# Sample attention of a hybrid decoder step: the first sequence's rows requested behind the last gate product, the last values in spare key buffers, the projection's first half tile split early

## The chip, the cores and the metric

One Trainium2 chip, one of its cores. The metric is the device time of one execution in microseconds, the median of several runs. Engines are named TensorE (PE in the profile), VectorE (DVE), ScalarE (ACT), GpSimd (POOL) and SyncE (SP); SyncE and GpSimd issue nearly all transfers here, each on a queue of its own, and both queues are worked off by the same 16 DMA engines.

## What is computed

One decoder layer for a prompt of 256 tokens and for 8 sampled sequences of 8 tokens each, all in float32 with weights shared. What matters here is the sampled sequences' attention over 2048 cached positions and a window of 512, followed by the attention projection:

```python
def nsa_sample(q, kv, cw, cache, page_table, win):
    past = cache[page_table].reshape(DB, past_len, N_KV_KINDS, N_KV_HEADS, HEAD_DIM)
    full = jnp.concatenate([past, kv_rows.astype(past.dtype)], axis=1)
    o_cmp, o_slc = nsa_global(q, full[:, :, 0], full[:, :, 1], full[:, :, 2], full[:, :, 3], q_pos, cw, False)
    wk = jnp.concatenate([win, jnp.stack([k_win, v_win], axis=2)], axis=1)
    o_win = local_attend(q, wk[:, :, 0], wk[:, :, 1], (diff >= 0) & (diff < WINDOW))
...
    o_attn = (g[:, :, 0] * o_cmp + g[:, :, 1] * o_slc + g[:, :, 2] * o_win).reshape(B, S, N_HEADS * HEAD_DIM)
    mixed = (jax.nn.sigmoid(m_attn) * (o_attn @ lw['w_attn_proj'])
             + jax.nn.sigmoid(m_conv) * (z @ lw['w_conv_proj']))
```

The cache lies in pages of 128 positions, 16 pages for a sequence; a page's selected keys, or its selected values, are 128 rows of 512 numbers (0.262 MB).

## The kernel before, in words

The whole layer is one program with the order of each engine written out by hand; semaphores tie the engines together. Ahead of the place in question stand the dense products of the input projection. The last of them is the attention gate (`T_MA`, 16 tiles of 128 output columns), and between its half tiles TensorE works the prompt's attention in 32 units (`unit_pe`); three more unit steps follow the last tile. Semaphores that the change uses: `s_chunk` counts half tiles multiplied (`2 * T_WA` is the last gate product), `s_sc` the units whose scores are done, `s_oev` the units stored, `s_kall` the copy of the new keys, `s_sel` 1 the start of the sample stage.

**The sample attention** (`sample_steps`) is a pipeline of 10 steps; a step works three sequences a, b, n at different depths. For n it turns the key rows (`keys_turn`, TensorE L1663) of four chunks of four pages, and of the window, from `krow[0..3]` and `krow[4 + par]`, and makes scores. For b it turns the probabilities and weighs value chunks 0 to 2 (`weigh_chunk`, L1690) from `vrow[0..2]`. For a it weighs chunk 3 and, in `weigh_rest`, the window's values from `vrow[4]`. Step 0 has only n = 0, step 8 only a = 6 and b = 7, step 9 only a = 7. A step begins with the products of the compressed keys `kc_s` (L1723).

**SyncE's queue** holds the keys (`keys_load`, L593, and `window_load`, L597). Chunk c of sequence b waits until TensorE has turned chunk c of sequence b - 1 (`s_ktr`, 20 for a sequence). The first sequence's chunks 0 to 2 are requested during the gate products, chunk 3 and the window behind `s_oev` 32, that is, when the prompt's last unit is stored. At the end it asks for the projection's first weight panel (L623) and then, behind a list of waits, for the gates and the convolution branch (`ga`, `mx`), and, when the last sample output is stored (`s_so`), for weight panel 2 (L557).

**GpSimd's queue** holds the stores of the gate tiles (`gate_store`, L773), then the compressed tiles (`compressed_keys`, L798, and `compressed_values`, L801) and the values (`values`, L827, L831 to L833). Each page needs its number read from memory first (L821). Chunk c of sequence b waits until chunk c of sequence b - 1 is weighed (`s_spv`, 5 for a sequence), and so does the window.

**The projection** (`T_WA`, 16 tiles) needs its operand `qo` split into a high and a low part (`act_hi` by ScalarE L1202, `act_lo` by VectorE L2454, in four groups of four row tiles), and each half tile of its weights split likewise (`hi`, L996, and `lo`, L2030). The first half tile of TensorE waits for two of the operand's groups.

Of the kernel before, what the change touches and what calls it, by code (L numbers as in the profile page):

```python
# [29 lines left out]
P = 128  # L30
# [75 lines left out]
def build_step(nc, A):  # L106
    ctx = ExitStack()
    with ctx:
# [153 lines left out]
        vrow = [at(f"vrow{i}", [P, 4, KVW], o) for i, o in enumerate((A_S, A_X, A_S + 8192, A_S + 16384, A_KV + 10240))]  # L262
        k_new_all = at("k_new_all", [P, 16, NSM], A_X + 24576)
        S_s = at("S_s", [P, PAST + NSTEP], A_RING + 24576)
        W_s = at("W_s", [P, WIN + NSTEP], A_RING + 24576 + 8224)
        C_s = at("C_s", [P, P], A_RING + 24576 + 8224 + 2080)
        PTs = at("PTs", [P, 20, P], A_RING + 35392)
        PTn = at("PTn", [NSTEP, 2, P], A_RING + 45632)
        PTcs = [at("PTcs0", [NC_S, P], A_RING + 46656), at("PTcs1", [NC_S, P], A_KV + 26624)]
        kc_s = [at("kc_s0", [P, NKV, NC_S], A_KV + 8192), at("kc_s1", [P, NKV, NC_S], A_RING + 47168)]  # L270
        vc_s = at("vc_s", [NC_S, 2, NKV, P], A_RING + 51232)
# [3 lines left out]
        vnew = [at("vnew0", [NSTEP, 2, KVW], A_M + 1024), at("vnew1", [NSTEP, 2, KVW], A_RING + 20480)]  # L275
# [151 lines left out]
        s_new = sem("new_rows_copied")  # L427
        s_vn = [sem(f"new_values_loaded{i}") for i in range(2)]
# [73 lines left out]
        def _(sp):  # L502
# [165 lines left out]
        def _(pool):  # L668
# [140 lines left out]
            pool.wait_ge(s_oev, NU)  # L809
# [6 lines left out]

            def values(b, par, more):

                for c in range(4):
                    for pg in range(4):  # L820
                        page = pool.value_load(page_ids[0:1, ds(b * NPAGE + 4 * c + pg, 1)], min_val=0, max_val=A["cache_nsa_kv"].shape[1] - 1)  # L821
                        if pg == 0:
                            pool.wait_ge(s_spv, b * 5 + c - 4 + 2 * CREDIT)
                            pool.sem_inc(s_pass[2], 1)
                            if c == 0 and more:
                                compressed(b + 1, 1 - par)
                        pool.dma_start(vrow[c][:, pg, :],  # L827
                                       cache[ds(page, 1), :, 3, :].rearrange("a p n -> p (a n)")).then_inc(s_vd[c], 16)
# [1772 lines left out]
```

## Time and profile before

| | |
|---|---|
| median of 3 runs | 3131.28 us (3129.73 to 3133.81) |
| the profiled execution's own time | 3132.91 us |
| its span in the trace | 3131.3 us |
| mean granted TensorE clock | 0.988 |
| TensorE, matmul busy | 3035.7 us (97%) |
| VectorE busy | 1529.2 us (49%) |
| ScalarE busy | 1189.6 us (38%) |
| moved by DMA | 624.26 MB, 199 GB/s over the span |
| sample attention | about 1713 to 1961 us |

A share over the whole span is a mean over stages with different limits. The DMA share can read a little over 1, as packets of several queues overlap on an engine. Times within the span are counted from its start.

### The profile page before, as it was taken

What the parts mean: (1) busy time and instruction counts of PE and PEld (TensorE: products, weight loads), DVE (VectorE), ACT (ScalarE), POOL (GpSimd) and SP (SyncE); (2) the same over time, 40 slices, a digit from 0 to 9 for tenths busy, and PEclk for the clock granted to TensorE, in tenths of its full rate; (3) what the DMA queues carried; (4) which work ended last, traced back from release to release, by engine and by line L of the source; (5) the groups of instructions that cost most, each with busy time, mean ns of one, the idle gap of its engine ahead of it and who ended that gap; (6) DMA issues with size and microseconds to landing.
All of it is one profiled execution on the core that took longest, in us unless ns stands there. A gap on an engine that the chain in (4) does not pass through costs nothing.

```text
span 3131.3 us, 59002 instructions
## 1 busy us (share of the span) xinstructions
PE 3035.7 (97%) x22466; PEld 2822.7 (90%) x22466; DVE 1529.2 (49%) x2673; ACT 1189.6 (38%) x1824; POOL 440.2 (14%) x584
## 2 busy tenths in 40 slices
PE   7999999999999999999999888999899999999998
PEld 6787877899999999999998566899899999999998
DVE  5333335454553433333575666555544444444454
ACT  5333334232232333333675343333433332433443
POOL 5444442000100010000100333000000000000000
PEclk9999999999999999999999999999999999999999
DMA  8766665677887886655432999655354544445442
GB/s 271 260 190 203 208 196 176 216 233 245 277 281 252 277 262 215 223 165 165 137 108 68 375 376 337 224 173 158 113 161 136 157 143 153 144 151 155 141 154 96
DMA packets 430271, 624.26 MB, mean 199 GB/s; under 512 B 14791, under 2 KB 358792, under 8 KB 428960
## 3 DMA queue, kind: packets, MB, share of 16 engines
q1 hardware_dynamic: 373058, 411.16, 41.2%
q0 software_dynamic: 56208, 210.81, 20.1%
q8 instruction: 96, 1.57, 0.2%
q10 hardware_dynamic: 864, 0.34, 0.0%
q14 instruction: 45, 0.37, 0.0%
HBM read 603.52 MB, written 35.25 MB: 204 GB/s over the span
## 4 chain that ended last, share of the span: by engine, by line
PE 91%; DMA 4%; SPq 2%; DVE 1%; issue 1%; ACT 0%; POOL 0%; POOLq 0%; ACTq 0%; DVEq 0%
PE bank L1478 22%; PE bank L1480 22%; PE bank L1479 22%; PE bank L1403 4%; PE bank L1401 4%; PE bank L1402 4%; PE bank L1344 3%; DMA sb_krow<-in_cache_nsa_kv 2%; PE bank L1432 2%; PE bank L1663 1%; PE bank L1365 1%; DMA sb_krow<-in_state_win_kv 1%; PE bank L1623 1%; DMA sb_raw<-in_w_in 1%; SPq L593 1%
## 5 line engine op out<-in xcount | busy, mean ns | idle before, releaser
L2030 DVE TENSOR_TENSOR sb_w_lo<-sb_raw,sb_w_hi 128x1024 fp32r<-128x1024 f32 x592 | 723.8, 1224 | 662.9 <-ACT sb_w_hi L996 642.1
L1478 PE MATMUL bank<-sb_act_hi,sb_w_hi 128*128 128x320 f32 x3200 | 1001.5, 313 | 15.5 <-DVE sb_w_lo L2030 8.5
L1480 PE MATMUL bank<-sb_act_lo,sb_w_hi 128*128 128x320 f32 x3200 | 991.1, 310 | 0.0
L1479 PE MATMUL bank<-sb_act_hi,sb_w_lo 128*128 128x320 f32 x3200 | 991.0, 310 | 0.0
L996 ACT ACTIVATE sb_w_hi<-sb_raw 128x1024 fp32r<-128x1024 f32 x592 | 623.7, 1055 | 856.0 <-PE bank L1480 826.8
L1478 PEld LDWEIGHTS bank<-sb_act_hi,sb_w_hi 128*128 128x128 f32 x3200 | 603.4, 189 | 28.9 <-issue 18.2
L1479 PEld LDWEIGHTS bank<-sb_act_hi,sb_w_lo 128*128 128x128 f32 x3200 | 603.5, 189 | 0.0
L1480 PEld LDWEIGHTS bank<-sb_act_lo,sb_w_hi 128*128 128x128 f32 x3200 | 602.8, 188 | 0.0
L1974 DVE TENSOR_TENSOR sb_keyT_lo<-bank,sb_keyT_hi 128x512 fp32r<-128x512 f32 x256 | 176.7, 691 | 296.5 <-ACT sb_keyT_hi L937 296.1
L1478 PE MATMUL bank<-sb_hid_hi,sb_w_hi 128*128 128x320 f32 x1024 | 317.5, 310 | 0.0
L1480 PE MATMUL bank<-sb_hid_lo,sb_w_hi 128*128 128x320 f32 x1024 | 316.4, 309 | 0.0
L1479 PE MATMUL bank<-sb_hid_hi,sb_w_lo 128*128 128x320 f32 x1024 | 316.4, 309 | 0.0
L697 POOL DMA_INDIRECT sb_chunks<-in_cache_nsa_kv,sb_rows_of x256 | 246.6, 963 | 269.4 <-PE bank L1344 206.8
L937 ACT ACTIVATE sb_keyT_hi<-bank 128x512 fp32r<-128x512 f32 x256 | 153.5, 600 | 307.6 <-PE bank L1344 307.5
L1401 PE MATMUL bank<-sb_keyT_hi,sb_w_hi 128*128 128x512 f32 x512 | 223.2, 436 | 0.8 <-ACT sb_sq_start L885 0.7
L1403 PE MATMUL bank<-sb_keyT_lo,sb_w_hi 128*128 128x512 f32 x512 | 202.4, 395 | 0.0
L1402 PE MATMUL bank<-sb_keyT_hi,sb_w_lo 128*128 128x512 f32 x512 | 201.9, 394 | 0.0
L1479 PEld LDWEIGHTS bank<-sb_hid_hi,sb_w_lo 128*128 128x128 f32 x1024 | 192.3, 188 | 0.0
L1478 PEld LDWEIGHTS bank<-sb_hid_hi,sb_w_hi 128*128 128x128 f32 x1024 | 192.3, 188 | 0.0
L1480 PEld LDWEIGHTS bank<-sb_hid_lo,sb_w_hi 128*128 128x128 f32 x1024 | 192.2, 188 | 0.0
L1344 PEld LDWEIGHTS bank<-sb_ident,sb_chunks 128*128 128x128 f32 x1024 | 126.9, 142 | 38.9 <-issue 9.7
L1344 PE MATMUL bank<-sb_ident,sb_chunks 128*128 128x128 f32 x1024 | 155.9, 276 | 0.8 <-DMA sb_chunks<-in_cache_nsa_kv,sb_rows_of 0.8
(386 smaller groups left out, 3319.8 us busy)
## 6 DMA issues: line engine op xcount, KB each, us to landing
sb_raw<-in_w_mlp SPq DMA_DIRECT2D x64, 2048.0 KB, 9.1
sb_raw<-in_w_in SPq DMA_DIRECT2D x60, 2048.0 KB, 8.5
sb_ada_half<-in_w_ada POOLq DMA_DIRECT2D x64, 1024.0 KB, 7.9
sb_ada_raw<-in_w_ada SPq DMA_DIRECT2D x16, 2048.0 KB, 16.8
sb_krow<-in_cache_nsa_kv SPq DMA_DIRECT2D x128, 256.0 KB, 12.1
sb_vrow<-in_cache_nsa_kv POOLq DMA_DIRECT2D x128, 256.0 KB, 6.6
sb_raw<-in_w_conv_proj SPq DMA_DIRECT2D x8, 2048.0 KB, 8.7
sb_raw<-in_w_attn_proj SPq DMA_DIRECT2D x8, 2048.0 KB, 8.8
```

The source lines that it names most:

```text
L697: pool.indirect_dma_start(out=chunks[:, r, :], out_offset=None, in_=rows_in, in_offset=bass.IndirectOffsetOnAxis(ap=rows_of[:, b, kind, r: ...
L937: act.activation(keyT_hi[:, k % 4, 0:KVW], bank[k % 4][:, :], ACT.Copy).then_inc(s_kt_hi, 1)
L996: act.activation(w_hi[:, (2 * t + ch) % 4], raw[:, (t // 2) % 2, CH * ch:CH * ch + CH, P * (t % 2):P * (t % 2) + P], ACT.Copy).then_inc(s_ ...
L1344: last = tr(bank[k % 4][:, P * h:P * h + P], chunks[:, k % CSTR, P * h:P * h + P], ident[:, :])
L1401: mm(hout, w1_hi[kind][:, w, :], k_hi, start=(w == 0), stop=False)
L1402: mm(hout, w1_lo[kind][:, w, :], k_hi, start=False, stop=False)
L1403: last = mm(hout, w1_hi[kind][:, w, :], k_lo, start=False, stop=(w == CLEN - 1))
L1478: mm(out, w_hi[:, buf, k, :], x_hi[:, kk, :], start=(kk == 0), stop=False)
L1479: mm(out, w_lo[:, buf, k, :], x_hi[:, kk, :], start=False, stop=False)
L1480: last = mm(out, w_hi[:, buf, k, :], x_lo[:, kk, :], start=False, stop=(kk == KT - 1))
L1974: V.tensor_tensor(keyT_lo[:, k % 4, 0:KVW], bank[k % 4][:, :], keyT_hi[:, k % 4, 0:KVW].bitcast(F32), ALU.subtract).then_inc(s_kt_ev, 1)
L2030: V.tensor_tensor(w_lo[:, buf], raw[:, (t // 2) % 2, CH * ch:CH * ch + CH, P * (t % 2):P * (t % 2) + P], w_hi[:, buf].bitcast(F32), ALU.su ...
```

## The change

Three edits, with new places in memory so that they are free of conflicts.

- **First sequence.** SyncE's chunk 3 waits for the last gate product (`s_chunk`) and no longer for the last unit's store; its window waits for the last unit's scores (`s_sc`) and the copy of the new keys. GpSimd asks for value chunks 0 and 3 behind the last gate product, for the window's values behind the last scores, and for chunks 1 and 2 behind the last unit's store; the compressed tiles of sequence 1 move behind all of them. `krow[3]` and `vrow[2]` exchange halves of their regions so that what comes early lies where the gate products' operands were.
- **Last sequence.** `last_values` asks for chunk 3 and the window values of sequence 7 into `krow[0]` and `krow[4]`, as soon as the first of these is turned, ahead of chunks 0 to 2. They have semaphores of their own (`s_vlast`). SyncE asks for `ga` and `mx` when chunk 2 is weighed (it was chunk 1, and the landing of chunk 3 and the window).
- **Projection.** ScalarE's and VectorE's parts of weight half tile 0 move ahead of the last sequence's mixing, and TensorE waits for one operand group at a time (`groups=(5, 6, 7, 8)`).

```diff
-        krow = [at(f"krow{i}", [P, 4, KVW], o) for i, o in enumerate((A_KV, A_RING, A_RING + 8192, A_X + 8192, A_KV + 18432, A_X + 28672))]
+        krow = [at(f"krow{i}", [P, 4, KVW], o) for i, o in enumerate((A_KV, A_RING, A_RING + 8192, A_S + 8192, A_KV + 18432, A_X + 28672))]
...
-            sp.wait_ge(s_oev, NU)
+            sp.wait_ge(s_chunk, 2 * T_WA + CREDIT)
             keys_load(0, 3)
+            sp.wait_ge(s_sc, NU)
+            sp.wait_ge(s_kall, 1)
             window_load(0, 0)
             sp.wait_ge(s_sel, 1)
...
-            sp.wait_ge(s_spv, 5 * (NB - 1) + 2 + 2 * CREDIT)
-            sp.wait_ge(s_vd[3], 64 * NB)
-            sp.wait_ge(s_vd[4], 16 * NB)
+            sp.wait_ge(s_spv, 5 * (NB - 1) + 3 + 2 * CREDIT)
+            sp.wait_ge(s_vlast[0], 64)
+            sp.wait_ge(s_vlast[1], 16)
...
-            pool.wait_ge(s_oev, NU)
             pool.wait_ge(s_chunk, 2 * T_WA + CREDIT)
             pool.wait_ge(s_kall, 1)
...
+            def last_values(b, par):
+
+                pool.wait_ge(s_ktr, 20 * b + 4 + 2 * CREDIT)
+                value_pages(b, 3, krow[0], s_vlast[0])
+                window_values(b, krow[4], s_vlast[1])
+                for c in range(3):
+                    pool.wait_ge(s_spv, b * 5 + c - 4 + 2 * CREDIT)
+                    pool.sem_inc(s_pass[2], 1)
+                    value_pages(b, c, vrow[c], s_vd[c])
+                new_values(b, par)
+
+            value_pages(0, 0, vrow[0], s_vd[0])
+            value_pages(0, 3, vrow[3], s_vd[3])
+            pool.wait_ge(s_sc, NU)
+            window_values(0, vrow[4], s_vd[4])
             compressed_values(0, 0)
+            pool.wait_ge(s_oev, NU)
+            value_pages(0, 1, vrow[1], s_vd[1])
+            value_pages(0, 2, vrow[2], s_vd[2])
             pool.wait_ge(s_rowdma[2], 16 * (3 + 2 + NB))
-            values(0, 0, True)
+            new_values(0, 0)
+            compressed(1, 1)
             values(1, 1, True)
...
-            values(NB - 1, 1, False)
+            last_values(NB - 1, 1)
...
+            hi(0, 4, T_WA, 0)
             act.wait_ge(s_spv, 5 * NB + 2 * CREDIT)
             act.wait_ge(s_so, NB + CREDIT)
             for g in range(4):
-                if g >= 2:
-                    hi(0, 4, T_WA, g - 2)
+                if g == 2:
+                    hi(0, 4, T_WA, 1)
...
-            dense_pe(T_WA, 16, act_hi, act_lo, (s_ev_d, ED_WA), groups=(6, 8))
+            dense_pe(T_WA, 16, act_hi, act_lo, (s_ev_d, ED_WA), groups=(5, 6, 7, 8))
...
+                lo(0, 4, T_WA, 0)
                 sample_dve(NB - 1, None, None, 1, False)
```

`value_pages`, `new_values` and `window_values` are the three parts of the old `values`, each with the buffer and the semaphore as arguments; `hi` and `lo` are unchanged.

How it moves the instructions. GpSimd, behind the gate tiles, before the change (`vrow` are the value buffers, `kc_s` and `vc_s` the compressed tiles):

```order
L773 DMA scratch_attn_gate<-sb_ga_st 128x320 x16
L801 DMA sb_vc_s<-scratch_vc 127x512
L821 TENSOR_LOAD sb_page_ids
L821 ISA x2
L798 DMA sb_kc_s_176<-scratch_kc 128x508
```

and with it:

```order
L776 DMA scratch_attn_gate<-sb_ga_st 128x320 x16
L822 TENSOR_LOAD sb_page_ids
L822 ISA x2
L823 ISA
L823 DMA sb_vrow_162<-in_cache_nsa_kv 128x512
...
L823 DMA sb_vrow_165<-in_cache_nsa_kv 128x512
L830 DMA sb_vrow_166<-in_state_win_kv 128x4x512
L804 DMA sb_vc_s<-scratch_vc 127x512
```

The first value pages now stand directly behind the gate tiles, eight of them ahead of the window and the compressed values, and the compressed keys of sequence 1 have moved behind eight more pages.

GpSimd at its end, the last requests of sequence 7 before the change (with buffer numbers):

```order
L827 DMA sb_vrow3_165<-in_cache_nsa_kv 128x512
L831 DMA sb_vnew1_183<-res_kv_sample 8x512
L832 DMA sb_vnew1_183<-res_win_sample 8x512
L833 DMA sb_vrow4_166<-in_state_win_kv 128x4x512
L846 DMA sb_x1_80<-scratch_x 128x5120
```

and with it, from the last page of chunk 3 to the end:

```order
L823 DMA sb_krow0_155<-in_cache_nsa_kv 128x512
L830 DMA sb_krow4_159<-in_state_win_kv 128x4x512
...
L823 DMA sb_vrow2_164<-in_cache_nsa_kv 128x512
L826 DMA sb_vnew1_183<-res_kv_sample 8x512
L827 DMA sb_vnew1_183<-res_win_sample 8x512
L875 DMA sb_x1_80<-scratch_x 128x5120
```

Chunk 3 and the window now lie in key buffers and come first; chunk 2 is the last large request.

VectorE at the projection's entry, before (`os_row` is the mixed output of the last sequence):

```order
L2422 TENSOR_TENSOR sb_og<-sb_st_194,sb_gate_s 128x3
L2370 TENSOR_SCALAR sb_os_row<-bank,sb_og 128x128
L2373 SCALAR_TENSOR_TENSOR sb_os_row<-bank,sb_og,sb_os_row 128x128 x2
L2386 TENSOR_SCALAR sb_qo<-bank 128x16x8
L2454 TENSOR_TENSOR sb_act_lo<-sb_qo,sb_act_hi 128x1280 x2
L2030 TENSOR_TENSOR sb_w_lo<-sb_raw,sb_w_hi 128x1024
```

and with it:

```order
L2458 TENSOR_TENSOR sb_og<-sb_st_194,sb_gate_s 128x3
L2066 TENSOR_TENSOR sb_w_lo<-sb_raw,sb_w_hi 128x1024
L2406 TENSOR_SCALAR sb_os_row<-bank,sb_og 128x128
L2409 SCALAR_TENSOR_TENSOR sb_os_row<-bank,sb_og,sb_os_row 128x128 x2
L2422 TENSOR_SCALAR sb_qo<-bank 128x16x8
L2491 TENSOR_TENSOR sb_act_lo<-sb_qo,sb_act_hi 128x1280 x2
```

The low part of weight half tile 0 has moved from behind two groups of the operand to ahead of the last mixing; ScalarE's high copy moves the same way.

## Rows read from the trace of the kernel before

**Rows 1.** Stretches: us; busy us of PE, PEld, DVE, ACT, POOL; clock; DMA share; GB/s.
```profile
1700.00:1720.00 20.00, 15.66 (x107) 13.31 (x106) 9.09 (x29) 6.71 (x14) 3.80 (x7) 0.74 0.26 80
1720.00:1940.00 220.00, 186.69 (x2500) 136.85 (x2504) 141.78 (x379) 87.05 (x193) 82.58 (x151) 0.95 1.04 375
```

**Rows 2.** Timeline of TensorE, the steps: start, us, line, what, [idle before <-releaser].
```profile
1736.51 0.39 PE L1723 MATMUL bank<-sb_kc_s,sb_q_s 128*32 128x127 f32 x8
...
1744.35 2.90 PE L1663 MATMUL bank<-sb_ident,sb_krow 128*128 128x128 f32 x16 [4.15 <-DMA sb_krow<-in_cache_nsa_kv]
...
1764.45 0.42 PE L1723 MATMUL bank<-sb_kc_s,sb_q_s 128*32 128x127 f32 x8
...
1789.47 0.42 PE L1723 MATMUL bank<-sb_kc_s,sb_q_s 128*32 128x127 f32 x8 [0.24 <-DVE sb_knew L2292]
...
1799.21 1.11 PE L1663 MATMUL bank<-sb_ident,sb_krow 128*128 128x128 f32 x4 [6.07 <-DMA sb_krow<-in_cache_nsa_kv]
...
1940.60 1.06 PE L1690 MATMUL bank<-sb_vrow,sb_PTs 128*32 128x128 f32 x32
```

**Rows 3.** Timeline of SyncE's queue, its two places.
```profile
1714.07 3.66 SPq L593 DMA_DIRECT2D sb_krow<-in_cache_nsa_kv  x4
...
1961.39 28.71 SPq L557 DMA_DIRECT2D sb_raw<-in_w_attn_proj  x3
```

**Rows 4.** Timeline of GpSimd's queue at the start and the end.
```profile
1707.05 0.54 POOL L773 DMA_DIRECT2D scratch_attn_gate<-sb_ga_st  x1 [11.44 <-ACT sb_ga_st L1139]
...
1717.64 0.54 POOL L827 DMA_DIRECT2D sb_vrow<-in_cache_nsa_kv  x1 [0.62 <-issue]
...
1754.37 0.55 POOL L798 DMA_DIRECT2D sb_kc_s<-scratch_kc  x1 [17.34 <-PE bank L1690]
...
1925.24 0.55 POOL L827 DMA_DIRECT2D sb_vrow<-in_cache_nsa_kv  x1 [5.22 <-PE bank L1690]
```

**Rows 5.** Timeline of TensorE, the last gate product.
```profile
1701.00 0.31 PE L1480 MATMUL bank<-sb_act_lo,sb_w_hi 128*128 128x320 f32 x1
```

**Rows 6.** Timeline of TensorE, the last two steps and the projection's first product.
```profile
1952.27 1.08 PE L1690 MATMUL bank<-sb_vrow,sb_PTs 128*32 128x128 f32 x32 [1.06 <-DMA sb_vrow<-in_cache_nsa_kv]
...
1956.75 1.91 PE L1690 MATMUL bank<-sb_vrow,sb_PTs 128*32 128x128 f32 x32 [3.05 <-DMA sb_vrow<-in_state_win_kv]
...
1966.84 0.64 PE L1478 MATMUL bank<-sb_act_hi,sb_w_hi 128*128 128x320 f32 x1 [5.81 <-DVE sb_w_lo L2030]
```

**Rows 7.** DMA by queue, 1920 to 1930; then issues: KB each, us to landing.
```profile
q0 software_dynamic: 741, 2.42, 64.5%
q1 hardware_dynamic: 841, 1.35, 38.6%
...
sb_kc_s<-scratch_kc POOLq DMA_DIRECT2D x1, 254.0 KB, 11.0
...
sb_krow<-in_state_win_kv SPq DMA_DIRECT2D x1, 1024.0 KB, 27.7
sb_vrow<-in_state_win_kv POOLq DMA_DIRECT2D x1, 1024.0 KB, 12.1
```

**Rows 8.** Timelines of ScalarE and VectorE at the projection's entry.
```profile
1959.38 0.35 DVE L2370 TENSOR_SCALAR sb_os_row<-bank,sb_og 128x128 f32<-128x128 f32 x1 [8.26 <-PE bank L1690]
...
1961.46 2.43 ACT L1202 ACTIVATE sb_act_hi<-sb_qo 128x1280 fp32r<-128x1280 f32 x2 [10.84 <-DVE sb_qo L2386]
1962.76 2.90 DVE L2454 TENSOR_TENSOR sb_act_lo<-sb_qo,sb_act_hi 128x1280 fp32r<-128x1280 f32 x2 [1.40 <-ACT sb_act_hi L1202]
...
1978.58 1.06 ACT L996 ACTIVATE sb_w_hi<-sb_raw 128x1024 fp32r<-128x1024 f32 x1 [8.59 <-DMA sb_raw<-in_w_attn_proj]
1979.67 1.23 DVE L2030 TENSOR_TENSOR sb_w_lo<-sb_raw,sb_w_hi 128x1024 fp32r<-128x1024 f32 x1 [6.68 <-ACT sb_w_hi L996]
```

**Rows 9.** Stretches of 10 us at the projection's start, columns as in rows 1.
```profile
1960.00:1970.00 10.00, 3.63 (x13) 3.34 (x14) 8.00 (x9) 8.54 (x8) 0.00 (x0) 0.50 1.03 433
1970.00:1980.00 10.00, 10.00 (x68) 10.00 (x68) 3.32 (x4) 1.06 (x1) 0.00 (x0) 0.98 1.06 351
```

More of the change, by code:

```diff
@@ L258, in build_step @@
         A_S = A_HI
-        krow = [at(f"krow{i}", [P, 4, KVW], o) for i, o in enumerate((A_KV, A_RING, A_RING + 8192, A_X + 8192, A_KV + 18432, A_X + 28672))]
+        krow = [at(f"krow{i}", [P, 4, KVW], o) for i, o in enumerate((A_KV, A_RING, A_RING + 8192, A_S + 8192, A_KV + 18432, A_X + 28672))]
         kT = at("kT", [P, 2, NKV, 512], A_S + 24576)
-        vrow = [at(f"vrow{i}", [P, 4, KVW], o) for i, o in enumerate((A_S, A_X, A_S + 8192, A_S + 16384, A_KV + 10240))]
+        vrow = [at(f"vrow{i}", [P, 4, KVW], o) for i, o in enumerate((A_S, A_X, A_X + 8192, A_S + 16384, A_KV + 10240))]
         k_new_all = at("k_new_all", [P, 16, NSM], A_X + 24576)
[L264 to L271, printed above, removed]
+        S_s = at("S_s", [P, PAST + NSTEP], A_RING + 23104)
+        W_s = at("W_s", [P, WIN + NSTEP], A_RING + 16384)
+        C_s = at("C_s", [P, P], A_RING + 16384 + 2080)
+        PTs = at("PTs", [P, 20, P], A_RING + 36864)
+        PTn = at("PTn", [NSTEP, 2, P], A_RING + 47104)
+        PTcs = [at("PTcs0", [NC_S, P], A_RING + 48128), at("PTcs1", [NC_S, P], A_KV + 26624)]
+        kc_s = [at("kc_s0", [P, NKV, NC_S], A_KV + 8192), at("kc_s1", [P, NKV, NC_S], A_X + 22528)]
+        vc_s = at("vc_s", [NC_S, 2, NKV, P], A_RING + 53248)
         A_M = A_RING + 55328
@@ L815, in compressed, with value_pages, new_values @@
                 compressed_values(b, par)
+            def value_pages(b, c, place, done):
+                for pg in range(4):
+                    page = pool.value_load(page_ids[0:1, ds(b * NPAGE + 4 * c + pg, 1)], min_val=0, max_val=A["cache_nsa_kv"].shape[1] - 1)
+                    pool.dma_start(place[:, pg, :], cache[ds(page, 1), :, 3, :].rearrange("a p n -> p (a n)")).then_inc(done, 16)
+            def new_values(b, par):
+                pool.dma_start(vnew[par][:, 0, :], A["out_kv_sample"][0, ds(b, 1), :, 3].rearrange("a s h d -> (a s) (h d)")).then_inc(s_vn[par], 16)
+                pool.dma_start(vnew[par][:, 1, :], A["out_win_sample"][0, ds(b, 1), WIN - NSTEP:WIN, 1].rearrange("a s h d -> (a s) (h d)")).then_inc(s_vn[par], 16)
@@ L817, in values, with window_values @@
+            def window_values(b, place, done):
+                pool.dma_start(place[:, :, :], win[ds(b, 1), :, :, 1, :].rearrange("a p c n -> p (a c) n")).then_inc(done, 16)
             def values(b, par, more):
                 for c in range(4):
[L820 to L828, printed above, removed]
+                    pool.wait_ge(s_spv, b * 5 + c - 4 + 2 * CREDIT)
+                    pool.sem_inc(s_pass[2], 1)
+                    if c == 0 and more:
+                        compressed(b + 1, 1 - par)
+                    value_pages(b, c, vrow[c], s_vd[c])
@@ new lines, in values @@
+                window_values(b, vrow[4], s_vd[4])
+            def last_values(b, par):
[3 more added lines that the diff above has]
+                for c in range(3):
+                    pool.wait_ge(s_spv, b * 5 + c - 4 + 2 * CREDIT)
+                    pool.sem_inc(s_pass[2], 1)
+                    value_pages(b, c, vrow[c], s_vd[c])
+                new_values(b, par)
@@ L1697, in weigh_chunk @@
                         pe.wait_ge(s_ktev[c % 2], prob_banks_before(q, c, drained) + 1 + CREDIT)
-                        pe.wait_ge(s_vd[c], q * 64 + 64)
-                    last = weigh(1, PTs[:, 4 * c + k, :], vrow[c][:, k, :], c == 0 and k == 0, False)
+                        if drained and c == 3:
+                            pe.wait_ge(s_vlast[0], 64)
+                        else:
+                            pe.wait_ge(s_vd[c], q * 64 + 64)
+                    last = weigh(1, PTs[:, 4 * c + k, :], (krow[0] if drained and c == 3 else vrow[c])[:, k, :], c == 0 and k == 0, False)
                     if k == 3:
@@ L2449, in _ @@
             for g in range(4):
-                if g >= 2:
-                    lo(0, 4, T_WA, g - 2)
+                if g == 2:
+                    lo(0, 4, T_WA, 1)
                 dve.wait_ge(s_z, 20 + g + 1)
```

13 lines of the change are left out of this document (7 added, 6 removed).

## The prediction

> **What bounds the kernel now.** The page's busy shares name TensorE, but they average stages with different limits, so I read the table of stretches first. Before 1720 us the DMA engines moved 80 GB/s and were 26% busy; from 1720 to 1940 they moved 375 GB/s at a busy share of 1.04, the highest in the table, while TensorE did only 186.7 of 220 us [rows 1]. The middle stretch is the sample attention, and it is bound by bytes. A sequence brings 16 key pages and 16 value pages of 0.262 MB, two windows of 1.05 MB and two compressed tiles of 0.26 MB: 11.0 MB, 29.3 us at 375 GB/s. TensorE's steps ran from 1736.51 (step 1) to 1940.60 (step 8), 204.1 us for seven, or 29.2 each, while step 2 (1764.45 to 1789.47), which waited for no transfer, took 25.0 [rows 2]. Other steps stopped for keys, 4.15 us at 1744.35 and 6.07 at 1799.21 [rows 2]. So a byte moved before 1720 is worth its time at 375 GB/s, as long as something remains requested afterwards, and TensorE could follow at 25 us a step.
>
> At the stage's start, SyncE asks for the first sequence's last key chunk only at 1714.07, and for the window behind it [rows 3]; GpSimd's queue sends its last gate tile at 1707.05 and its second value page at 1717.64 [rows 4]. The last gate product started at 1701.00 [rows 5]. The DMA engines have nothing from there to 1714 but that one gate tile.
>
> At its end, TensorE waits 1.06 us for the eighth sequence's chunk 3 and 3.05 us for its window values [rows 6], because GpSimd may overwrite their buffers only after the seventh sequence used them. Then the projection waits 5.81 us for its operands [rows 6].
>
> **Term 1, the early start.** Now SyncE sends four key pages from 1701.3 and the window at about 1706. GpSimd begins at 1707.8, and at 1.16 us a page (0.62 idle and 0.54 of issue, [rows 4]) its eight pages are out by 1717.1, and the window values at once after. By 1720 that is 2.1 MB from SyncE, about 3.1 MB delivered from GpSimd and some 0.4 MB of the second sequence's keys: 5.6 MB, against 1.6 before (80 GB/s over 20 us). The lead is 4.0 MB, 10.7 us at 375 GB/s.
>
> Part of it is lost. GpSimd has nothing to ask for until the first value chunk is weighed (it sat idle 17.34 us before 1754.37, [rows 4]); that weighing moves little, to about 1751. SyncE alone sends four pages, 1.05 MB, in 3.66 us [rows 3], at most 287 GB/s, and only as TensorE frees buffers. Up to 1751 everything that may be asked for is: 13.4 MB for sequence 0's rest and sequence 1's keys, and ten pages of sequence 2's keys, 2.6 MB, together 16.0; the engines could move 5.6 + 11.6 = 17.2. The hole is 1.2 MB or 3.3 us. Bounds: 0 (the backlog lasts) and 6 us (half of the lead). Lead kept: 10.7 - 3.3 = **7.4 us**.
>
> A new wait stands in the same place: the compressed keys of sequence 1 leave GpSimd behind 16 pages and a window, near 1730, where before they went ahead of the first page. One such load landed 11.0 us after issue [rows 7], with a full queue ahead of it; with two thirds of that here, step 1 starts near 1737, about as before. That costs nothing as long as the bytes bound: step 1 without its 4.15 us wait [rows 2] takes 23.8 us, step 2 25.0, so TensorE is at the second key chunk of step 3 near 1789.5 (3.7 us into it), and that chunk's bytes arrive at 1799.2 - 7.4 = 1791.8. The DMA engines still arrive last.
>
> **Term 2, the last values asked for early.** Chunk 3 and the window values of the eighth sequence, 2.1 MB, go to two key buffers already turned. GpSimd sat idle 5.22 us before 1925.24, after the seventh sequence's requests [rows 4], and now fills that gap. The gain: the waits of 1.06 and 3.05 us go, and with them the slow last products: 32 of one form took 1.91 us after the wait and 1.08 before it [rows 6], 0.8 us, and the eight behind them some 0.2 more in proportion. The cost: those bytes move ahead of the last key window, which landed 27.7 us after its request, near 1936 [rows 7]. Strictly ahead, that is 2.1 MB / 375 = 5.6 us; at the other end nothing, as GpSimd's queue was busy anyway until 1931 (the window values sent just before that gap took 12.1 us to landing, [rows 7]). From 1920 to 1930 GpSimd's queue moved 2.42 MB and SyncE's 1.35: SyncE's never stopped [rows 7]. I take 1.0 us, nearer the lower end, since only 1931 to 1936 is contested. The Trainium skill (DMA: Bandwidth & Descriptors, section Queues, rings and completion order) says each engine takes turns between the queues that have work, a packet from each; by that rule the cost stays low, and if requests were served in order of issue it would be the 5.6. The rows agree with the turns. Chunks 0 to 2 stand behind the 2.1 MB too; chunk 2 was weighed without a wait, 2.1 us before the 1952.27 of chunk 3 [rows 6], so its reserve is small, and I charge 1.0, between nothing and the 4.1 us of waits that went. Term 2 without the window's delay: 1.06 + 3.05 + 1.0 - 1.0 = **4.1 us**; the delay takes **1.0** back.
>
> **Term 3, the projection's entry.** The high copy and the low part of weight half tile 0 move ahead of the last sequence's mixing, where ScalarE and VectorE are idle (10.84 us before 1961.46 and 8.26 us before 1959.38, [rows 8]); that cover hides both, and without it they would cost what such a copy and such a low part take, 1.06 + 1.23 us [rows 8]. The panel they read is asked for already when the eighth sequence's third key chunk is turned (L623), and no copy waited for it. The first product now needs one group of the operand: VectorE's first group ends 1.45 us after 1962.76, so 1964.3 against 1966.84, 2.5 us. What is late next is panel 2: asked for when the last sample output is stored (1961.39, [rows 3]), behind 5.2 MB of gates, and split from 1978.58; its low part ends at 1980.9 [rows 8]. TensorE started at 1966.84 and makes 48 products a tile, at 68 in 10 us [rows 9] 7.1 us, and its first ones ran at a granted clock of 0.50 [rows 9], some 1.5 us more; so it reached tile 2 near 1982.4, with 1.5 us in hand. Starting 2.5 us earlier, it waits 1.0. The gates' load moves with the last chunk, so its lead on panel 2 (4.5 us) stays. Term 3: 2.5 - 1.0 = **1.5 us**, bounds 0.5 and 2.5.
>
> **The new places in memory** move no work. The added semaphores cost one wait each on queues that would wait there anyway: nothing.
>
> **Sum**: 7.4 - 1.0 + 4.1 + 1.5 = 12.0 us. Against the profiled execution's own 3132.9 that gives 3120.9; this execution lies 1.6 us over the median of the three runs, so the median to expect is **3119.3**. Everything after the projection is bound by TensorE and shifts as it is. A difference under 0.2% (6.3 us) can't be told from none here.
>
> **The rivals.**
> *TensorE, not bytes, keeps the first steps.* GpSimd's crowded queue delivers the compressed keys late: requested at 1730 and landed after the full 11.0 us [rows 7], step 1 starts at 1741, 4.5 us later than before; the DMA engines run empty meanwhile, and the lead falls from 7.4 to about 2. Against it: the backlog is smaller here than where that landing was seen. Sum 2 - 1 + 4.1 + 1.5 = 6.6, a median near 3125, on the edge of the bound. Chance 14%.
> *The early requests don't come out early.* If something in front of them in either queue holds (the gate store, or the copy of the new rows), terms 2 and 3 remain: 4.6 us, 3126.7. Against it, the last store leaves at 1707.05 already. Chance 7%.
> *Slower.* One mechanism: value rows taken before keys. If the 2.1 MB go strictly ahead, the last key window lands 5.6 us later, and chunk 2 behind them, which at the best had 2 us in hand, is 3.4 us late, so of the tail's 5.1 us only 1.7 stays. With 1.5 at the entry that is 2.4 us slower before the start's lead; it decides only if that lead is under 2.4 us. With a lead of zero, 3133.7. The measured shares speak against it. Chance 5%, most of it inside 0.2%.
> *More than forecast.* No hole in the early stage and nothing charged in the tail: 10.7 + 5.1 + 2.5 = 18.3, 3113. It is the far end of the forecast, just below the range, since three terms would have to reach their best at once.
>
> **How the numbers follow.** The forecast has 74%: its bounds (a hole of 0 to 6 us, the window's delay of 0 to 5.6, the entry's 0.5 to 2.5) rarely add up on one side, so 3114.5 to 3124.5. The range reaches to 3127 to take in the first two rivals. Faster by over 0.2%: 74 and half of the first rival, and a little of the second, 82%. Within it 14%, slower 4%.
>
> **What would show it.** The table of stretches should have over 250 GB/s from 1700 to 1720, and a dip between 1740 and 1752. The last key window should be turned near 1930, with no wait for window values in the last step; the first projection product some 3 us after the last sample output is stored; and a TensorE wait of about 1 us at its third tile. Wrong would be: step 1 later than 1738, step starts further on less than 4 us earlier than before, or waits of several microseconds for value chunks 0 to 2 of the last sequence.

## The result, and the profile after

| | before | changed |
|---|---|---|
| median | 3131.77 us (20 runs, 3125.07 to 3135.73) | 3126.98 us (20 runs, 3124.44 to 3133.31) |
| profiled execution, its own time | 3132.91 us | 3128.08 us |
| its span | 3131.3 us | 3126.5 us |

The ratio is 0.9987 (95% interval 0.9982 to 0.9993): 4 us faster (2 to 6), where 12.0 was forecast. The median lies 0.02 us inside the range, which ends at 3127, and within the bound of 0.2%; the gain is under half of the forecast.

Single executions scatter by some us ahead of the place in question: the sample stage's first product started at 1713.47 before and at 1711.92 now. So positions inside the stage are compared as distances from that product. "Stage length" is the distance from it to the projection's first product: 253.4 us before (1713.47 to 1966.84), 247.2 now (1711.92 to 1959.07).

The table of stretches of the changed kernel, first the two of [rows 1], then tens of us. Columns: stretch and length; busy us of PE, PEld, DVE, ACT and POOL; granted clock; DMA share; GB/s.

```profile
1700.00:1720.00 20.00, 14.81 (x102) 12.09 (x104) 9.69 (x30) 8.24 (x18) 7.21 (x13) 0.74 0.72 234
1720.00:1940.00 220.00, 185.77 (x2531) 137.41 (x2527) 142.43 (x380) 85.67 (x188) 81.69 (x150) 0.94 1.02 361
...
1720.00:1730.00 10.00, 9.58 (x84) 6.18 (x76) 7.33 (x23) 3.58 (x6) 5.34 (x10) 1.00 1.01 336
1730.00:1740.00 10.00, 2.78 (x39) 1.54 (x36) 4.28 (x11) 0.00 (x0) 0.00 (x0) 0.67 1.05 339
1740.00:1750.00 10.00, 9.58 (x72) 8.08 (x71) 5.42 (x16) 7.50 (x19) 0.00 (x0) 0.82 0.96 348
1750.00:1760.00 10.00, 10.00 (x148) 7.78 (x149) 7.89 (x20) 4.18 (x7) 3.97 (x8) 1.00 0.88 275
```

The same tens of us of the kernel before:

```profile
1720.00:1730.00 10.00, 7.79 (x61) 4.63 (x61) 6.41 (x21) 3.92 (x9) 4.56 (x9) 1.00 1.03 371
1730.00:1740.00 10.00, 7.52 (x72) 5.77 (x72) 6.53 (x17) 2.27 (x4) 4.26 (x8) 0.83 1.05 385
1740.00:1750.00 10.00, 5.85 (x36) 4.06 (x35) 3.47 (x10) 5.24 (x17) 0.00 (x0) 0.83 1.04 377
1750.00:1760.00 10.00, 10.00 (x141) 7.70 (x140) 7.38 (x20) 3.65 (x7) 3.24 (x6) 1.00 1.06 373
```

The early start worked: 4.7 MB moved by 1720, against 1.6. From 1720 to 1760 it is the other way: 13.0 MB (336 + 339 + 348 + 275 GB/s, 10 us each) against 15.1. Of 3.1 MB of lead 1.0 is left at 1760, and 0.6 of that is only that this stage began 1.55 us earlier. Of the 2.1 MB that went, 0.8 went from 1720 to 1740, at a share of 1.01 to 1.05, so with the engines busy, and 1.3 from 1740 to 1760, where the share fell to 0.96 and 0.88. By 1930 nothing is left: both kernels had then moved the same bytes since 1700 (before, then changed).

```profile
1700.00:1930.00 230.00, 192.98 (x2490) 143.19 (x2490) 144.96 (x394) 90.77 (x201) 84.05 (x153) 0.93 0.97 350
```

```profile
1700.00:1930.00 230.00, 190.58 (x2472) 141.92 (x2471) 143.91 (x392) 90.32 (x200) 84.52 (x154) 0.92 0.99 350
```

TensorE did 2.78 us of work from 1730 to 1740. Its timeline (start, us, line, what, [idle before <-releaser]) says why; these are the starts of steps 0 to 4:

```profile
1711.92 0.65 PE L1759 MATMUL bank<-sb_kc_s,sb_q_s 128*32 128x127 f32 x8 [0.49 <-DVE sb_rowf L2347]
...
1738.65 0.65 PE L1759 MATMUL bank<-sb_kc_s,sb_q_s 128*32 128x127 f32 x8 [6.26 <-DMA sb_kc_s<-scratch_kc]
...
1762.40 0.42 PE L1759 MATMUL bank<-sb_kc_s,sb_q_s 128*32 128x127 f32 x8
...
1787.49 0.42 PE L1759 MATMUL bank<-sb_kc_s,sb_q_s 128*32 128x127 f32 x8 [0.24 <-DVE sb_knew L2328]
...
1820.53 0.42 PE L1759 MATMUL bank<-sb_kc_s,sb_q_s 128*32 128x127 f32 x8 [0.23 <-DVE sb_knew L2328]
```

Step 1 stood 6.26 us for its compressed keys and began 26.7 us into the stage (before: 23.0). Its waits for key rows are gone in return, so step 2 began at 50.5 (before 51.0), step 3 at 75.6 (76.0), step 4 at 108.6 (108.9). Up to here nothing is gained. The two queues, GpSimd and then SyncE:

```profile
1707.13 0.54 POOL L823 DMA_DIRECT2D sb_vrow<-in_cache_nsa_kv  x1 [1.10 <-issue]
...
1727.88 0.56 POOL L801 DMA_DIRECT2D sb_kc_s<-scratch_kc  x1
1728.43 0.54 POOL L804 DMA_DIRECT2D sb_vc_s<-scratch_vc  x1
1752.29 0.55 POOL L801 DMA_DIRECT2D sb_kc_s<-scratch_kc  x1 [23.32 <-PE bank L1720]
```

```profile
1700.52 3.66 SPq L594 DMA_DIRECT2D sb_krow<-in_cache_nsa_kv  x4
1704.28 0.39 SPq L598 DMA_DIRECT2D sb_krow<-in_state_win_kv  x1
1716.54 17.45 SPq L594 DMA_DIRECT2D sb_krow<-in_cache_nsa_kv  x16
1734.02 1.27 SPq L598 DMA_DIRECT2D sb_krow<-in_state_win_kv  x1
1743.27 18.98 SPq L594 DMA_DIRECT2D sb_krow<-in_cache_nsa_kv  x16
```

The compressed keys left at 1727.88 and landed 10.6 us later; TensorE went on at 1738.65. The keys of sequence 2 start at 1743.27, when step 1 has turned the first chunk; in the kernel before it was 1743.33. SyncE had sent its last request before that at 1734.02, so it stood idle for about 8 us. GpSimd's idle time before the next compressed tile grew from 17.34 us [rows 4] to 23.32.

At the end of the stage, TensorE's timeline (L1720 weighs values, L1508 are the projection's products):

```profile
1951.33 1.08 PE L1720 MATMUL bank<-sb_krow,sb_PTs 128*32 128x128 f32 x32
...
1952.69 1.08 PE L1720 MATMUL bank<-sb_krow,sb_PTs 128*32 128x128 f32 x32
...
1959.07 0.60 PE L1508 MATMUL bank<-sb_act_hi,sb_w_hi 128*128 128x320 f32 x1 [3.36 <-DVE sb_act_lo L2491]
...
1976.72 0.42 PE L1508 MATMUL bank<-sb_act_hi,sb_w_hi 128*128 128x320 f32 x1 [2.00 <-DVE sb_w_lo L2066]
```

Both waits of [rows 6] for last values are gone, and the slow products behind them (1.91 us) take 1.08. The first projection product waits 3.36 us and no longer 5.81. But the third tile now waits 2.00 us for VectorE's low part of panel 2. ScalarE and VectorE (compare [rows 8]) show that it is the panel that is late; ScalarE first:

```profile
1974.35 1.06 ACT L1025 ACTIVATE sb_w_hi<-sb_raw 128x1024 fp32r<-128x1024 f32 x1 [10.63 <-DMA sb_raw<-in_w_attn_proj]
```

```profile
1953.01 1.23 DVE L2066 TENSOR_TENSOR sb_w_lo<-sb_raw,sb_w_hi 128x1024 fp32r<-128x1024 f32 x1 [1.60 <-ACT sb_w_hi L1025]
...
1975.44 1.23 DVE L2066 TENSOR_TENSOR sb_w_lo<-sb_raw,sb_w_hi 128x1024 fp32r<-128x1024 f32 x1 [8.91 <-ACT sb_w_hi L1025]
```

The stretch from the first product to the end took 1167.4 us, against 1164.5 before, so of the 6.2 us by which the stage is shorter 3.0 are lost behind it in this execution; the wait of 2.0 is part of that.

So up to the projection's first product the end gave what it should (step 7 began at 196.0 us, before 195.9, and the stage is 6.2 us shorter), and the beginning gave next to nothing. Two theories. **A**: the compressed keys of sequence 1 come too late; TensorE's stall frees the key buffers late, SyncE's requests for sequence 2 wait for them, and the lead in bytes runs out with nothing more to ask for. **B**: the lead is lost anyway, to buffers that are not free yet and to a lower rate at full share.

### The profile page after: what moved, and what is told of

It reads as the page before. It is cut to its first block, busy times and chain, and to the rows that moved or that the text cites. A ratio compares the mean times of both kernels' runs of the same rounds, so it can differ in the third digit from the quotient of the medians.

```text
span 3126.5 us, 58996 instructions
## 1 busy us (share of the span) xinstructions
PE 3037.6 (97%) x22466; PEld 2826.1 (90%) x22466; DVE 1529.3 (49%) x2673; ACT 1189.5 (38%) x1824; POOL 438.3 (14%) x584
## 4 chain that ended last, share of the span: by engine, by line
PE 90%; DMA 5%; SPq 2%; issue 1%; DVE 1%; ACT 0%; POOLq 0%; ACTq 0%; POOL 0%; DVEq 0%
PE bank L1508 22%; PE bank L1510 22%; PE bank L1509 22%; PE bank L1431 4%; PE bank L1433 4%; PE bank L1432 4%; PE bank L1374 4%; PE bank L1462 2%; DMA sb_krow<-in_state_win_kv 1%; DMA sb_raw<-in_w_attn_proj 1%; SPq L594 1%; PE bank L1395 1%; DMA sb_raw<-in_w_in 1%; PE bank L1653 1%; PE bank L1693 1%
## 5 line engine op out<-in xcount | busy, mean ns | idle before, releaser
L1508 PE MATMUL bank<-sb_act_hi,sb_w_hi 128*128 128x320 f32 x3200 | 1002.0, 313 | 13.9 <-DVE sb_act_lo L2084 5.5
L1508 PEld LDWEIGHTS bank<-sb_act_hi,sb_w_hi 128*128 128x128 f32 x3200 | 603.5, 189 | 27.7 <-issue 20.6
L1508 PE MATMUL bank<-sb_hid_hi,sb_w_hi 128*128 128x320 f32 x1024 | 317.5, 310 | 0.0
L1508 PEld LDWEIGHTS bank<-sb_hid_hi,sb_w_hi 128*128 128x128 f32 x1024 | 192.2, 188 | 0.0
```

What stands on the lines that cost most here:

```text
L1508: mm(out, w_hi[:, buf, k, :], x_hi[:, kk, :], start=(kk == 0), stop=False)
```

## The experiments

Twelve kernels in three groups of four, each timed against the kernel before on the same chip in five rounds; the kernel before had medians of 3130.72, 3132.64 and 3131.63 us in the three groups. Intervals are about 0.1% wide to either side (3 us), so differences of 1 or 2 us are read from stage lengths, and with care: each of those is one execution. Kernels that differ only behind the stage had 247.2 and 247.6 us (the changed kernel and the one with panel 2 moved), or 242.1 and 240.3 (the same two with the compressed tiles first), and starts of single steps differ by several us between kernels alike up to there.

### Each edit alone

**The first sequence's edit alone** (last sequence's and projection's edits undone; SyncE still asks for the gates behind chunk 2, as chunk 2's new place lies there).

> The early start of the first sequence alone, on the kernel before. Theory A (the compressed keys of sequence 1, now late in GpSimd's queue, hold TensorE in step 1, so that SyncE's requests for sequence 2 come no earlier than before): between 1.0 us slower and 1.5 us faster than before, with TensorE waiting 5 to 7 us for compressed keys at step 1 and every step from the third on starting within 1 us of before, counted from the first step's start. Rival of the prediction (term 1 holds and something at the end eats it): 7 us faster.

Measured: 3129.37 us, ratio 0.9993 (0.9984 to 1.0002), 1.4 us faster. Step 1 waited 6.16 us for its compressed keys. Steps 3 and 4 began 75.8 and 106.0 us into the stage, against 76.0 and 108.9. The edit that was forecast at 7.4 gives 1.4, and the rival, which had 7 us, falls. But the beginning was not as empty as theory A had it: step 4 was 3 us early and step 7 4.2 us (191.7 against 195.9), more than the expectation allowed, and at the first product 1.6 us of that were left (stage length 251.8). The changed kernel, with the same beginning, had its steps 4 and 7 at 108.6 and 196.0, so how much of it is scatter is open.

**The last sequence's edit alone.**

> The last sequence's values in spare key buffers alone. The trace of the changed kernel shows the end of the sample stage 3.8 us closer to the start of its step 8. Theory: 3 to 4 us faster than before, with no wait for value chunk 3 or window values in the last step. Rival (the requests ahead of the last key window delay that window): 1 us faster or less, with a wait of 2 us or more for the last key window.

Measured: 3127.57 us, ratio 0.9988 (0.9979 to 0.9997), 3.2 us faster, with a stage length of 248.6, 4.7 shorter. No wait for chunk 3 or the window values, none for the last key window, and the cost that was foreseen further on: chunks 1 and 2, now behind 2.1 MB, are waited for 0.98 and 1.66 us, as the timeline of TensorE shows.

```profile
1944.51 1.08 PE L1710 MATMUL bank<-sb_vrow,sb_PTs 128*32 128x128 f32 x32 [0.98 <-DMA sb_vrow<-in_cache_nsa_kv]
...
1948.05 1.08 PE L1710 MATMUL bank<-sb_vrow,sb_PTs 128*32 128x128 f32 x32 [1.66 <-DMA sb_vrow<-in_cache_nsa_kv]
```

**The projection's edit alone.**

> The early split of the projection's first half tile alone, with TensorE waiting for one operand group at a time. The first product comes 2.4 us earlier after the last stored sample output. Theory (panel 2 is late next and gives most of it back): 0 to 1 us faster than before, with TensorE waiting 1.5 to 2.5 us at its third tile for the low part of panel 2. The prediction said 1.5 us faster with a wait of 1.0.

Measured: 3129.79 us, ratio 0.9997 (0.9987 to 1.0006), 0.9 us faster. The first product waited 3.36 us. The wait at the third tile did not come: this execution's granted clock was 0.65 from 1960 to 1970, so TensorE was slower to get there, and panel 2 landed in 17.1 us, against 18.2 in the changed kernel. What follows the first product took 1166.3 us, against 1164.5 in the execution before and 1165.8 in the last experiment, which has no such edit; so this stretch scatters by over 1 us by itself.

The three together are 5.5 us (1.4 + 3.2 + 0.9), about what the change gives. Within the intervals they are not seen to work against each other.

### The compressed keys earlier

**First of all.** One line of GpSimd's program moves:

```diff
+            compressed(1, 1)
             value_pages(0, 0, vrow[0], s_vd[0])
...
             new_values(0, 0)
-            compressed(1, 1)
```

> The changed kernel with the compressed tiles of sequence 1 requested ahead of the first value page. Theory A: step 1 starts within 1 us of the end of step 0, the wait of 6.3 us for compressed keys is gone, and the time falls by 4 to 6 us against the changed kernel, to 3120 to 3123. Theory B (the lead is lost to freed buffers and to a lower rate whatever the compressed keys do): step 1 starts earlier, TensorE waits for key rows in steps 1 to 3 in its place, and the time stays within 1.5 us of the changed kernel.

Measured: 3120.48 us, ratio 0.9963 (0.9949 to 0.9976), 10.2 us faster than before, and 5 to 6.5 us faster than the changed kernel: theory A. One sign of theory B came too, a wait for key rows in step 1, of 3.79 us. TensorE's starts of steps 1 to 4:

```profile
1732.40 0.43 PE L1759 MATMUL bank<-sb_kc_s,sb_q_s 128*32 128x127 f32 x8
...
1738.62 3.68 PE L1693 MATMUL bank<-sb_ident,sb_krow 128*128 128x128 f32 x16 [3.79 <-DMA sb_krow<-in_cache_nsa_kv]
...
1759.70 0.42 PE L1759 MATMUL bank<-sb_kc_s,sb_q_s 128*32 128x127 f32 x8
...
1784.46 0.42 PE L1759 MATMUL bank<-sb_kc_s,sb_q_s 128*32 128x127 f32 x8 [0.25 <-DVE sb_knew L2328]
...
1814.65 0.42 PE L1759 MATMUL bank<-sb_kc_s,sb_q_s 128*32 128x127 f32 x8 [0.23 <-DVE sb_knew L2328]
```

From the stage's start at 1711.86 these are 20.5, 47.8, 72.6 and 102.8 us; in the changed kernel 26.7, 50.5, 75.6 and 108.6. The stage length is 242.1 and no longer 247.2. SyncE's queue asks for sequence 2 as step 1 frees the buffers, 6.3 us earlier:

```profile
1736.96 19.93 SPq L594 DMA_DIRECT2D sb_krow<-in_cache_nsa_kv  x16
```

and the stretches behind it move more:

```profile
1720.00:1730.00 10.00, 9.58 (x83) 6.18 (x76) 7.12 (x22) 3.76 (x7) 4.97 (x10) 1.00 0.99 293
1730.00:1740.00 10.00, 5.26 (x63) 3.79 (x56) 6.83 (x17) 2.72 (x7) 0.36 (x1) 0.86 1.04 377
1740.00:1750.00 10.00, 10.00 (x98) 6.95 (x97) 5.29 (x18) 5.38 (x14) 0.40 (x1) 0.80 1.05 387
1750.00:1760.00 10.00, 10.00 (x150) 7.30 (x152) 8.11 (x20) 3.58 (x6) 4.72 (x10) 1.00 1.03 320
```

From 1730 to 1760 that is 10.8 MB against 9.6 in the changed kernel; with the stretch before, in which less moved, it is 13.8 against 13.0. The difference grows: by 1930 it is 2.1 MB, some 5.5 us at 375 GB/s, about what the stage is shorter (5.1).

```profile
1700.00:1930.00 230.00, 197.14 (x2561) 147.13 (x2559) 148.32 (x402) 93.37 (x206) 87.72 (x160) 0.94 1.01 359
```

A part of theory B stays. The kernel before moved 15.1 MB from 1720 to 1760, this one 13.8, at a share of 0.99 or more in all four stretches (293 GB/s from 1720 to 1730, 320 from 1750 to 1760). These 1.3 MB, 3.4 us at 375 GB/s, are lost to a lower rate of busy engines and not to missing requests.

**In the middle**: the same line behind value chunk 3, ahead of the window values.

> The changed kernel with the compressed tiles of sequence 1 between value chunk 3 and the window values: they leave GpSimd near 1716 and no longer at 1728. Theory A says only that they must be there when step 0 ends: they land near 1727, no wait at step 1, and the time is within 1 us of the kernel that asks for them first, some 5 us faster than the changed kernel. Rival (it is the order of the bytes that counts, whoever waits): half of that gain.

Measured: 3120.39 us, ratio 0.9969 (0.9959 to 0.9979), 11.2 us faster than before. The tile left at 1715.20, and step 1 did not wait for it. It need only be there when step 0 ends.

**The first sequence's edit alone, with the compressed tiles first.**

> The early start of the first sequence alone, with the compressed tiles of sequence 1 requested ahead of the first value page. With them late it was 0.7 to 1.4 us faster than before. Theory A (the late compressed keys ate the lead): 6 to 7.5 us faster than before, the size that the prediction gave to its first term. Rival (the other two edits are needed for it, as the larger lead is spent at the end): 3 us faster or less.

Measured: 3124.22 us, ratio 0.9977 (0.9968 to 0.9987), 7.4 us faster (4 to 10 by the ratio). That is the size of the prediction's first term, once the keys are not late. The one execution that was profiled shows less: a stage length of 248.6 us, 4.8 under the kernel before and 3.2 under the same edit with the keys late.

### The compressed keys later, in the kernel before

**Behind value chunk 2.**

> The kernel before, in which one thing is made late: the compressed tiles of sequence 1 go behind the 12 pages of value chunks 0 to 2, where they went ahead of all. They should be requested near 1731 and land near 1742, so step 1 starts some 5 us late. Theory A (a late step 1 holds back SyncE's requests for sequence 2, and those bytes are lost): 4 to 6 us slower than before, although TensorE waited 4.15 us for key rows in that step anyway. Rival (the prediction's words, it costs nothing while the bytes bound): within 1 us of before.

Measured: 3132.57 us, ratio 1.0 (0.9991 to 1.0009): the same, as the rival said and not theory A. But it was no test of what it was meant for. The tile left at 1730.57 as planned and landed 6.4 us later, not 11, so step 1 waited 1.74 us and still began 22.5 us into the stage, before 23.0: the window wait of 2.19 us that the kernel before has at the end of step 0 (at 1731.25) had shrunk to 0.18. The later wait for key rows went from 4.15 to 3.92. A small delay is free here. The window wait of the kernel before:

```profile
1731.25 3.44 PE L1663 MATMUL bank<-sb_ident,sb_krow 128*128 128x128 f32 x16 [2.19 <-DMA sb_krow<-in_state_win_kv]
```

**Behind everything of sequence 0.**

```diff
-            values(0, 0, True)
+            for c in range(4):
+                pool.wait_ge(s_spv, c - 4 + 2 * CREDIT)
+                pool.sem_inc(s_pass[2], 1)
+                value_pages(0, c, vrow[c], s_vd[c])
+            pool.wait_ge(s_spv, 2 * CREDIT)
+            pool.sem_inc(s_pass[2], 1)
+            new_values(0, 0)
+            window_values(0, vrow[4], s_vd[4])
+            compressed(1, 1)
```

> The kernel before, with the compressed tiles of sequence 1 behind all other requests of sequence 0, its window values too. They should be requested near 1738 and land near 1745, so that step 1 starts 8 us late. TensorE waited 4.15 us for key rows in that step anyway. Theory A (what passes that reserve holds back the requests of sequence 2, and the bytes not moved meanwhile are lost): 3 to 5 us slower than before, with a lower GB/s between 1745 and 1760. Rival (no price while the bytes bound): within 1 us of before.

Measured: 3136.75 us, ratio 1.0021 (1.001 to 1.0032), 5.1 us slower. The wait, and the stretch in which the bytes are missing:

```profile
1744.87 0.65 PE L1751 MATMUL bank<-sb_kc_s,sb_q_s 128*32 128x127 f32 x8 [11.64 <-DMA sb_kc_s<-scratch_kc]
```

```profile
1750.00:1760.00 10.00, 9.26 (x108) 6.76 (x106) 6.14 (x21) 5.96 (x16) 1.51 (x3) 1.00 0.80 276
```

The kernel before has a window wait of 2.19 us at the end of step 0 and waits for key rows of 1.23 and 4.15 us in step 1, and none of the three is left here. So they absorb 7.6 of the 11.6 us: step 1 began 9.4 us later in the stage than in the kernel before, step 2 4.6 us later (55.6 against 51.0), for 5.1 us lost (6.8 by the stage length, 260.2). SyncE asked for sequence 2 at 1748.92. The late tile has a price of its own, without the rest of the change, once its stall outlasts the waits it replaces.

### Do bytes bound, and how far down is TensorE?

```diff
-                    value_pages(b, c, vrow[c], s_vd[c])
+                    for pg in range(4):
...
+                        pool.dma_start(vrow[c][:, pg, 0:256], cache[ds(page, 1), :, 3, 0:256].rearrange("a p n -> p (a n)")).then_inc(s_vd[c], 16)
```

> As the kernel with the compressed tiles first, but of every value page of sequences 1 to 6 only the first half of the columns is loaded; the other half keeps what an earlier sequence left there. This takes 12.6 MB out of the stage, 33.5 us at 375 GB/s, and leaves TensorE's work whole. Theory (bytes bound the stage, and TensorE alone could go at 25 us a step): the steps take 24.5 to 26 us each, the DMA engines fall to 310 to 330 GB/s, and the kernel is 25 to 30 us faster than the one with full pages. Rival (the steps were bound by GpSimd's issue time or by the order of requests): less than 12 us faster.

Measured: 3101.3 us, 19.2 us faster than with full pages. The time fell to TensorE's pace: steps 2 to 7 went from 1758.33 to 1883.96, 25.1 us each, against 28.7 with full pages (1759.70 to 1903.04), at 335 GB/s and a clock of 0.99:

```profile
1760.00:1930.00 170.00, 157.10 (x2391) 116.50 (x2389) 121.37 (x322) 76.47 (x171) 73.88 (x135) 0.99 0.98 335
```

The theory stands, its size was wrong: 33.5 us of bytes were removed, but TensorE is the bound after some 19 of them. A lead in bytes can't bring much more than that here. The DMA share hardly fell, to 0.98 at 335 GB/s, though the steps no longer waited for bytes (0.74 and 0.78 us for compressed keys from step 2 to step 7). A share near 1 alone does not show that bytes bind; TensorE's waits do.

### The end: panel 2, and more at the start

**Panel 2 ahead of the larger gates.**

```diff
             for part, tiles in enumerate((slice(0, 4), slice(4, KT))):
+                if part == 1:
+                    sp.wait_ge(s_so, NB + CREDIT)
+                    panel((T_WA, 2), w_attn[:, :, 256:512])
...
-            sp.wait_ge(s_so, NB + CREDIT)
-            panel((T_WA, 2), w_attn[:, :, 256:512])
```

> The changed kernel, with SyncE asking for the projection's panel 2 ahead of the larger part of the gates and the convolution branch (tiles 4 to 15) and no longer behind it. Theory (the entry's gain is given back because panel 2 waits behind those bytes): panel 2 lands in 8 to 12 us and no longer in 18, TensorE does not wait at its third tile, and the time falls by 2 us against the changed kernel. Rival (the products at the half clock or the operand groups hold the first tiles anyway): the wait goes and the time stays within 0.5 us.

Measured: 3126.53 us, ratio 0.9976 (0.9967 to 0.9985), 6.1 us faster than before, where the changed kernel is 4.8: some 1.3 us, which the intervals don't separate. The panel landed in 9.9 us (changed kernel 18.2), and no wait stands at the third tile; what follows the first product took 1165.8 us and no longer 1167.4.

**Both.**

> Compressed tiles of sequence 1 first, and panel 2 ahead of the larger part of the gates. If both effects are their own they add: 10.2 us from the first against the kernel before, 2 more from the second, 3118 to 3119.

Measured: 3122.02 us (6 runs, 3117.37 to 3127.13), ratio 0.9964 (0.9952 to 0.9976), 10.6 us faster. Expected were 12, so the second effect is not seen to add in the medians; stage length 240.3, and 1164.5 us behind it. In the kernel with the compressed tiles first the wait at the third tile was only 0.58 us anyway.

**And SyncE asks for value chunk 0 of the first sequence.**

> As the last, and SyncE, idle from about 1706 to 1716 us, asks for the first sequence's value chunk 0 in GpSimd's place, so that more is in flight before 1720. By 1720 that is up to 1 MB more, 2.8 us at 375 GB/s. Theory H (the prediction's hole: until the first value chunk is weighed nothing more can be requested, so a larger lead empties the queues earlier): 0 to 1 us faster than the kernel without it, with lower GB/s from 1740 to 1750. Rival (bytes bound all along): 2 to 3 us faster.

Measured: 3117.83 us (5 runs), ratio 0.9949 (0.9935 to 0.9962), 14.8 us faster than before: the fastest of all, 4.2 under the last one, more than either expectation, with overlapping intervals. Its trace shows less: stage length 239.7 (0.6 shorter), and 18.7 MB moved from 1700 to 1760, as many as without it. By 1720 it had moved 4.0 MB, and the kernel without it 4.5, so the extra lead that both expectations start from was not there, and theory H's sign, fewer GB/s from 1740 to 1750, did not come (387 against 385). This run decides for neither, and whether the median's 4 us are real stays open.

## Why the prediction was wrong

**Bytes bind, TensorE could go at 25 us a step**: right (25.1 with fewer bytes).

**Term 1, forecast 7.4, measured 1.4: this is the step that failed**, and in it one sentence, that the compressed keys' new wait "costs nothing as long as the bytes bound". Two things were wrong in it. The size: the landing was put at two thirds of 11.0 us, and it took 10.6, so step 1 came 26.7 us into the stage and not the 23.5 of the forecast (1737). And the logic: I checked only that TensorE, starting late, would still be at the second chunk of step 3 before its bytes arrived at 1791.8. Those bytes were taken as on their way, but they are requested only when TensorE frees a buffer. A late step 1 moves the requests too: the keys of sequence 2 left at 1743.27 with the stall and at 1736.96 without it. Putting the tile first brings the edit alone to 7.4 us by the medians (4 to 10), to 4.8 by the stage length. "Bound by bytes" holds only while the queues have something to ask for; each queue hung on TensorE here. The first rival (step 1 late, engines short of requests, 6.6 us in sum) named this. Its number was still 2 us too high, and the engines did not run empty: their share was 1.05, 0.96 and 0.88 from 1730 to 1760.

**The lead of 4.0 MB by 1720** was 3.1 (4.7 against 1.6); GpSimd's queue delivered 2.35 MB and not 3.1. The rate after it was taken as 375 GB/s and was 336 to 348 at a share of about 1. The forecast took 3.3 us off the lead for a hole without requests between 1740 and 1751. With the keys in time there was no such hole (share 1.05 and 1.03 from 1740 to 1760), and 3.4 us of bytes were lost to the lower rate instead. So that the edit with the tile first gives 7.4 by the medians is in part luck: the lead was smaller, and the loss was of another kind. In the changed kernel a hole came, later than forecast and behind the stall: 275 GB/s at a share of 0.88 from 1750 to 1760.

**Term 2, forecast 4.1 less 1.0: right in sum.** Alone it gave 3.2 (4.7 by the stage length). Two of its sizes missed in opposite directions. The 1.0 for the last key window was not paid: it landed 220.1 us into the stage where the edit stood alone and 218.7 in the changed kernel, before 222.6. The chunks behind the 2.1 MB cost more than their 1.0 (waits of 0.98 and 1.66 us where the edit stood alone, none in the changed kernel). That GpSimd's 2.1 MB didn't push SyncE's window back agrees with the turn-taking of the Trainium skill (DMA: Bandwidth & Descriptors, section Queues, rings and completion order). The slower rival, which needed them strictly ahead, had nothing for it.

**Term 3, forecast 2.5 - 1.0, measured 0.9.** The first product waits 3.36 us and no longer 5.81: 2.45, the forecast 2.5. The wait at the third tile was 2.0 and not 1.0: panel 2 took 18.2 us to land, 1.1 more than before. That is a mis-sized subtraction; the mechanism was right. The clock did little: from the first product to the third tile, without its wait, TensorE took 15.6 us, before 15.8.

**What was to show it**: over 250 GB/s up to 1720 (it was 234), a dip between 1740 and 1752 (it lay at 1750 to 1760), and as a sign of failure step 1 later than 1738 (1738.65) and later steps less than 4 us early. Those signs said it. The last key window was to be turned near 1930; TensorE came to it at 1934.85, without a wait.

## What to carry to other kernels

When requests are moved forward, look for the small load that now leaves last and for who waits on it: 0.25 MB behind 16 pages cost 5 to 6.5 us here by the medians (3 to 5 by the stage lengths), and one moved line gave it back. In a ring of buffers the transfer bound and the engine bound are not alternatives: a stall of the consumer is a stall of the requests unless the queue holds work for longer than the stall. Weigh a new wait against the waits that it replaces (7.6 of 11.6 us where the tile was made late in the kernel before), and charge the rest in full.

## What was unexpected of the hardware

A busy share near 1 didn't mean the same rate. From 1720 to 1730 the engines were at 1.03 and 371 GB/s before, at 1.01 and 336 in the changed kernel, and at 0.99 and 293 with the compressed tiles first. By queue (packets, MB, share of 16 engines), first before, then changed:

```profile
q0 software_dynamic: 634, 2.10, 57.3%
q1 hardware_dynamic: 838, 1.61, 45.0%
```

```profile
q0 software_dynamic: 681, 2.40, 69.6%
q1 hardware_dynamic: 527, 0.96, 31.8%
```

An engine spent 0.145 us on a packet of GpSimd's queue before (57.3% of 160 engine-us by 634) and 0.164 after, 0.086 and 0.097 on one of SyncE's. The packets of one queue became fewer and those of both slower; why wasn't found, and no run here isolates it.

The same load of 254 KB took from 4.6 to 10.6 us to land: 4.6 ahead of the first page in the kernel before, 6.4 behind 12 pages there, 9.6 behind 16 pages and a window there, and 10.6 in the changed kernel, where those had been asked for early. Longer queues ahead go with later landings, but at the head of GpSimd's queue in the kernel with the tile first it still took 8.5, with 2.1 MB of SyncE's requests on the same engines. No run isolates it.

After the 6.26 us stall TensorE's first eight products took 0.65 us in place of 0.42, with a granted clock of 0.67 from 1730 to 1740 (level 1.2 GHz for part of it), so a stall also slows what follows it. In the kernel with half the value pages, with 0.74 and 0.78 us of waits for transfers in the steps and 3.95 and 1.55 at the end, the clock was 0.99 from 1760 to 1930.
